# Merge stage of a hybrid RWKV / MoE layer: who begins the loads and stores, and in which order branches and products are taken

**Profile.** The page is one execution under the profiler, slowest core; times in us unless marked ns, Lnnn a source line. Parts: engine busy times, 40 slices in busy tenths (PEclk is TensorE's granted clock), DMA queues, the critical chain, the costliest instruction groups (busy, mean ns, idle before and its releaser), DMA issues. The chain is left out here.

```text
span 3973.8 us, 57271 instructions
## 1 busy us (share of the span) xinstructions
PE 3506.0 (88%) x20775; PEld 2738.0 (69%) x20776; DVE 1693.1 (43%) x3581; ACT 851.7 (21%) x1710; POOL 1279.8 (32%) x1852
## 2 busy tenths in 40 slices
PE   8999999996899999999789879889889949999960
PEld 4677666664799999999688767777778844444430
DVE  2444444443554445444644534434443342222227
ACT  1222222222233333332211111111121101111113
POOL 0333333332455555552222323323332310000013
PEclk9999999997899999999899989999999959999985
DMA  8323222224323333332644734543544444765226
GB/s 290 107 101 106 95 95 89 96 96 147 96 64 97 99 101 102 102 100 70 222 172 178 275 135 151 186 172 141 185 158 155 186 168 165 262 223 188 90 106 217
DMA packets 319589, 574.80 MB, mean 145 GB/s; under 512 B 124447, under 2 KB 220829, under 8 KB 309661
## 3 DMA queue, kind: packets, MB, share of 16 engines
q1 hardware_dynamic: 280732, 496.36, 36.4%
q0 software_dynamic: 11952, 43.52, 3.4%
q10 hardware_dynamic: 26704, 32.12, 2.2%
HBM read 402.29 MB, written 169.64 MB: 144 GB/s over the span
## 5 line engine op out<-in xcount | busy, mean ns | idle before, releaser
L2550 PE MATMUL c_ps<-front 128*128 128x256 f32 (+1 forms) x3200 | 663.9, 370 | 70.2 <-ACT c_s L1888 31.8
L2550 PEld LDWEIGHTS c_ps<-front 128*128 128x128 f32 x3200 | 581.7, 196 | 145.0 <-ACT c_s L1888 33.8
L739 PE MATMUL a_ps<-front,a_hT 128*128 128x512 f32 (+1 forms) x1088 | 416.1, 540 | 3.4 <-DVE a_mix L641 3.4
L3105 PE MATMUL e_ps<-front,e_xT 128*128 x784 | 347.7, 597 | 2.3 <-DVE e_xT L3067 2.3
L733 PE MATMUL a_ps<-a_hT,front 128*128 128x128 f32 x2992 | 344.3, 277 | 2.3 <-ACT a_hT L404 2.3
L733 PEld LDWEIGHTS a_ps<-a_hT,front 128*128 128x128 f32 x2992 | 341.0, 193 | 6.2 <-issue 2.9
L739 PEld LDWEIGHTS a_ps<-front,a_hT 128*128 128x128 f32 x1088 | 204.0, 190 | 199.5 <-issue 187.0
L3105 PEld LDWEIGHTS e_ps<-front,e_xT 128*128 128x128 f32 x784 | 149.5, 191 | 191.8 <-issue 191.7
L963 POOL TENSOR_TENSOR b_tmp<-b_tt,b_ta 128x126 f32<-128x126 f32 (+22 forms) x496 | 192.0, 387 | 246.6 <-DMA b_ta<-s_a 209.0
L2550 PE MATMUL c_ps<-c_ys,front 128*128 128x256 f32 x896 | 216.9, 398 | 44.7 <-DVE c_t L2355 36.2
L2550 PE MATMUL c_ps<-front,c_ms 128*128 128x256 f32 x896 | 203.2, 389 | 45.3 <-ACT c_s L1888 33.7
(11 more groups left out here) (377 smaller groups left out, 5424.7 us busy)
## 6 DMA issues: line engine op xcount, KB each, us to landing
front<-s_ws SPq DMA_DIRECT2D x48, 1792.0 KB, 7.7
front<-in_exp_w SPq DMA_DIRECT2D x48, 1024.0 KB, 10.1
s_ws<-front SPq DMA_DIRECT2D x16, 1792.0 KB, 9.8
s_D<-a_shared SPq DMA_DIRECT2D x34, 768.0 KB, 5.9
front<-s_D SPq DMA_DIRECT2D x34, 768.0 KB, 7.5
s_yr<-e_yo ACTq DMA_DIRECT2D x49, 512.0 KB, 2.6
front<-s_wt SPq DMA_DIRECT2D x6, 3584.0 KB, 11.6
front<-s_A SPq DMA_DIRECT2D x34, 512.0 KB, 6.0
```

Source lines behind the costliest of these rows:

```text
L739: ins = nc.tensor.matmul(ps[:, bank, 0:width], hT[b][:, k, :], win[:, k, c:c + width], start=k == 0, stop=k == KD - 1)
L2550: return nc.tensor.matmul(out, lhsT, rhs, start=start, stop=stop)
L3105: return nc.tensor.matmul(out, lhsT, rhs, start=start, stop=stop)
```

**Starting point.**

| | us |
|---|---|
| median of 3 runs | 3998.41 |
| lowest, highest | 3992.49, 4005.43 |
| the profiled execution | 3975.57 |
| its span | 3973.8 |
| mean granted TensorE clock | 0.934 of full speed |
| merge stage, in the profile | about 1888 to 3216 |

**Computes.**

```python
z = h @ lp['w_in']                      # its last 3 * D_MODEL columns are the gates
g_conv, g_rwkv, g_sgu = jnp.split(jax.nn.sigmoid(gates), 3, axis=-1)
merged = (g_conv * (y_conv @ lp['proj_conv'])     # 256  x 1024
          + g_rwkv * (y_rwkv @ lp['proj_rwkv'])   # 512  x 1024
          + g_sgu * (y_sgu @ lp['proj_sgu']))     # 256  x 1024
x = x + ga1 * (merged @ lp['w_out'])
h = rms_norm(x, lp['norm2_g']) * (1 + sc2) + sh2  # h2 below: the router's and the experts' input
# y_rwkv = ((ya + yb, normalised in each head) * lnx_w + bonus) * g
```

**Patch.**

- Stores of the tiles x and h2, and all loads of y tiles from tile 5 on, are begun by ScalarE instead of SyncE, at other places of the order.
- The middle branch is now the spatial gating (one k block), the last one RWKV (two k blocks); gate weights are swapped to match. The sums of yS are made in two parts, the convolution and gating blocks first.
- In the first w_out set of a group the products of raw quadrants (q 0, 3, 1) come first, those of sums after them.
- The norm of the last two tiles of the group before, their turning and their logits come later by one or two sets. At the start of the stage the first gate product stands ahead of the context, and y tiles are turned later.

```diff
-    for i, w in enumerate((whole[0], whole[1], proj, whole[2])):
+    for i, w in enumerate((whole[0], whole[2], proj, whole[1])):
...
-        PROD = ((0, 0), (5, 1), (6, 2), (1, 0), (4, 3), (2, 4), (3, 5))
+        BANK = {0: 0, 5: 1, 6: 2, 1: 0, 4: 3, 2: 4, 3: 5}
+        PROD, PROD_W = (0, 5, 6, 1, 4, 2, 3), (0, 3, 1, 5, 6, 4, 2)
...
+        def load_y(e, i):
+            if i == 4:
+                e.wait_ge(s["yf_ok"], 1)
+            elif i >= 5:
+                e.wait_ge(s["yT_ps"], 1 if i == 5 else i - 1)
+                e.wait_ge(s["yf_ok"], i)
...
 # SyncE
-                load_y(0)
+                load_y(sp, 0)
                 load_chunk(0, 0, 1)
-                load_y(1)
+                load_y(sp, 1)
+                load_y(sp, 2)
                 sp.dma_start(lnx[:, :], io["rwkv_lnx_w"].partition_broadcast(P)).then_inc(s["lnx_in"], 16)
+                load_chunk(0, 0, 2)
...
-                load_y(2)
-                load_chunk(0, 0, 2)
-                load_y(3)
-                load_y(4)
                 load_cs(0)
+                load_y(sp, 3)
                 load_chunk(0, 0, 3)
+                load_y(sp, 4)
...
-                        if g > 0:
-                            if at == 0:
-                                store_h(4 * g - 4)
-                                store_x(4 * g - 2)
-                                store_x(4 * g - 1)
-                            if at == 1:
-                                store_h(4 * g - 3)
-                            if at == 4:
-                                store_h(4 * g - 2)
-                            if at == 5:
-                                store_h(4 * g - 1)
-                        if at == 6 and not last:
-                            load_y(4 * g + 5)
                         if at == 12:
-                            if not last:
-                                load_y(4 * g + 6)
...
-                        if at == 24 and not last:
-                            load_y(4 * g + 7)
...
-                        if at == 26 and not last:
-                            load_y(4 * g + 8)
                         if at == 27:
-                            store_x(4 * g)
-                            store_x(4 * g + 1)
...
 # ScalarE, tile_square and tile_turned
+                    act.dma_start(scr["x2"][TILES[ti]], x_of(ti)).then_inc(st_x[ti % 4], 16)
...
+                    act.wait_ge(s["h2_ok"], ti + 1)
+                    act.dma_start(scr["h2"][TILES[ti]], h2_of(ti)).then_inc(s["st_h"], 16)
                     act.wait_ge(s["lg_ps"], ti)
...
 # ScalarE, the sets (i = 4 * g + 5)
                         if at == 24:
                             if more:
                                 y_turned(i)
                                 y_turned(i + 1)
+                                load_y(act, i + 2)
...
+                        if more and at == (5 if first else 2):
+                            load_y(act, i)
+                        if more and at == 9:
+                            load_y(act, i + 1)
                         if more and at == 25:
                             y_root(i + 2)
+                        if more and at == 26:
+                            load_y(act, i + 3)
...
 # VectorE
                         if not first and at == 1:
                             dve.wait_ge(s["cs_in"], 128 * (g + 1))
+                            y_sums(g, 0)
+                            tile_norm(4 * g - 3)
+                        if not first and at == 4:
                             dve.wait_ge(s["yT_ok"], 2 * (4 * g + 5))
-                            for k in range(4):
-                                token_sums(yS, g, s["ys_ok"], k)
-                            tile_norm(4 * g - 3)
-                        if not first and at == 2:
+                            y_sums(g, 1)
+                        if not first and at == 4:
                             tile_norm(4 * g - 2)
-                        if not first and at == 4:
+                        if not first and at == 6:
                             tile_norm(4 * g - 1)
...
 # TensorE
-                KBS = ((0,), (1, 2), (3,))
+                KBS = ((0,), (3,), (1, 2))
...
-                    for at, (q, bank) in enumerate(PROD):
+                    for at, q in enumerate(PROD_W if w == 0 else PROD):
...
                         if at == 0:
                             pe.wait_ge(s["ma_ok"], 8 * (g + 1))
-                            product(q, bank, left_, own, range(4), n)
-                        elif at == 1:
+                        if at == 1:
+                            pe.wait_ge(s["pm_ok"], 36 * (g + 1))
+                        if at < 3:
+                            product(q, left_, own, range(4), n)
+                        elif at == 3:
                             pe.wait_ge(s["ms_ok"], 4 * (4 * g + 3))
...
+                gate_set(0, 0, 0, 0, PROD[:1])
                 context(0)
...
                         if first and at < 24:
+                            if at == 2:
+                                turn_y(0)
+                                context(2)
                             c = {0: 1, 1: 2, 2: 3, 4: 4}.get(r)
-                            if at == 1:
-                                turn_y(0)
-                            if c is not None and 4 * j + c < 16:
+                            if c is not None and 4 * j + c < 16 and at != 1:
                                 context(4 * j + c)
...
```

More of the change, by code:

```diff
@@ L1642, in piece, with product_ended @@
             return ring[:, 2 * p * CHUNK:(2 * p + 2) * CHUNK]
+        def product_ended(e, n, q):
+            order = PROD_W if n % SETS == 24 else PROD
+            e.wait_ge(s["p_ps"], 7 * n + order.index(q) + 1)
         def set_ended(e, g, at):
@@ L1684, in y_loaded @@
                 e.wait_ge(y_in[0], 48 * (1 if i == 0 else i - 2))
+        def load_y(e, i):
[4 more added lines that the diff above has]
+                e.wait_ge(s["yf_ok"], i)
+            ya_, yb_, ob_ = y_bufs(i)
+            done = y_in[i if 1 <= i <= 3 else 0]
+            e.dma_start(ya_, scr["Y0"][YTILE[i]]).then_inc(done, 16)
+            e.dma_start(yb_, scr["Y1"][YTILE[i]]).then_inc(done, 16)
+            e.dma_start(ob_.rearrange("p a n -> p (a n)"), scr["O"][YTILE[i]]).then_inc(done, 16)
         def part(i, k):
@@ L1883, in first_copy @@
                 def first_copy(n):
-                    act.wait_ge(s["p_ps"], 7 * n + 1)
+                    product_ended(act, n, 0)
                     if n >= 2:
@@ L1998, in _ @@
                                 x_gate(j, 1)
-                            if r == 1:
-                                if at == 1:
-                                    y_turned(0)
+                            if at == 2:
+                                y_turned(0)
+                            if at == 2 or (r == 1 and j > 0):
                                 x_last_product(j)
@@ L2007, in _ @@
                         if first and at == 2:
+                            y_turned(1)
+                            y_turned(2)
+                        if first and at == 3:
                             y_turned(3)
+                        if first and at == 5:
                             y_turned(4)
@@ L2016, in _ @@
                             y_root(3)
+                        if first and at == 3:
                             y_square(4)
-                            y_turned(1)
-                            y_turned(2)
+                        if first and at == 4:
                             y_root(4)
@@ L2059, in _ @@
                                 tile_turned(4 * g - 3)
-                            if at == 2:
+                            if at == 3:
                                 tile_logits(4 * g - 3)
-                            if at == 3:
+                            if at == 4:
                                 tile_turned(4 * g - 2)
-                            if at == 4:
+                            if at == 6:
                                 tile_logits(4 * g - 2)
-                            if at == 5:
                                 tile_turned(4 * g - 1)
-                            if at == 6:
+                            if at == 7:
                                 tile_logits(4 * g - 1)
@@ L2242, in token_sums, with y_sums @@
                         combine(own, S4, A12, S2, ALU.subtract, done)
+                def y_sums(g, part_):
+                    n, ks = 2 * g + part_, (slice(0, 4, 3), slice(1, 3))[part_]
+                    for at, (to, x, y, op) in enumerate(((S1, A21, A22, ALU.add), (S2, S1, A11, ALU.subtract),
+                                                         (S3, A11, A21, ALU.subtract), (S4, A12, S2, ALU.subtract))):
+                        if at in (1, 3):
+                            dve.wait_ge(s["ys_ok"], 4 * n + at // 2 + 1)
+                        v.tensor_tensor(yS[:, to, ks, :], yS[:, x, ks, :], yS[:, y, ks, :], op).then_inc(s["ys_ok"], 1)
```

(72 more changed lines are left out.)

35 lines of the change are left out of this document (3 added, 32 removed).

**Estimate beforehand.** The merge stage was taken as bound by TensorE, its idle time being kernel time. Savings of 131 + 20 us less 13 and 20 gave 118 us, of which 110 were taken: 3888 us, range 3850 to 3935.

**Outcome.** The edit saved 3.7% of the run time.

| | before | changed |
|---|---|---|
| median, us | 4001.92 (4 runs) | 3854.23 (4 runs) |
| lowest, highest | 3992.49, 4015.19 | 3849.50, 3862.51 |
| ratio, 95% interval | | 0.9631, 0.9597 to 0.9664 |
| span of the profiled execution | 3973.8 | 3847.7 |
| merge stage in that profile | 1328.7 | 1192.9 |

The kernel is 148 us faster by the medians; the forecast was 3888 us, range 3850 to 3935. The stage is measured from the end of the last scan record of TensorE to the end of the last router-logits record. It is 135.8 us shorter. The two profiled executions differ by 126.1 us, because the scan, whose code is the same, happened to end 7.0 us later in the profile after, and the stages behind the merge took 2.6 us longer there. Of 13 later runs of the kernel before, twelve scattered from 3968 to 4015 us; the thirteenth, 4029 us, is counted as a slow run, and the ratios leave it out.

A forecast was written before the change was run, and what follows sets the result against it.

The forecast's parts named there:

- sets 7 and 13: Merge stage: TensorE's waits of 7.01 and 8.83 us, from ScalarE squaring a late-loaded y tile; 31 us counted as saved.
- two context products: Merge stage, first group: TensorE's context waits come from late loads of y tiles 5 and 6; 19 us counted as saved.
- Set 5 and set 3: Merge stage: set 5 waits 9.03 us because VectorE waits for the h2 store; 27 and 8 us counted as saved.
- Set 25: Merge stage: waits 12.96 us because ScalarE squares a late-loaded y tile; 25 us of 34 in three groups counted as saved.
- the product order in w_out: TensorE's wait for sums before w_out: only 5 us saved, since the second raw product still waits for GpSimd.
- The start of the stage: Start of the merge stage: 12 us counted as saved, with the y turn out of the way.
- The tail: End of the merge stage: 4 us counted as saved.
- The slow records after a pause: TensorE runs slow for a moment after a pause; about 15 pauses at 1.5 us give 20 us more.
- The two prices: Merge stage losses: 13 us for adjacent short projection sets (0.8 us in 16 places), 20 us for ScalarE's waits.
- The forecast's case against itself: ScalarE's waits stop TensorE 8 us in some 20 sets, short pair costs 2 us each; 4020 us; chance of slower 0.03.

**Why the prediction was right in its main part, and where it was not.**

**The main cause.** The stage works in four groups of 28 sets, a set being one product of two matrices, which TensorE takes as seven products of quadrants. The merge stage became 135.8 us shorter (1328.7 to 1192.9 us in the profiles), the kernel 148 us faster (4001.92 to 3854.23 us, ratio 0.9631, interval 0.9597 to 0.9664), because pauses of TensorE are gone that came from SyncE's order of work: loads of y tiles stood behind waits for the end of a set, and a norm on VectorE came while a store of h2 that SyncE had begun late was still under way. Two parts of the change are the whole of it. With only the y loads moved to ScalarE the kernel took 3905.63 us and the stage 1246.8 us; with only the norms of the last two tiles (with their shifts, turns and logits) put later by one or two sets 3958.49 us and 1292.0 us; with these two together 3852.47 us and 1192.8 us, the same as with everything. The branch order, the product order, the start of the stage and the stores on ScalarE added nothing that can be seen in the kernel's time; the product order and the start were not measured by themselves, but the kernel without them is as fast. The two parts help each other, 135.9 us together against 81.8 + 36.7: with the norms later but the y loads late, GpSimd waited 12.96 us for a y tile ahead of the shift that TensorE needed, and TensorE 11.8 us in each of two groups.

**The y loads: right.** The forecast counted 31 us at sets 7 and 13 and 19 us at two context products. Sets 7 and 13 no longer wait (31.2 us before), and the context products wait 1.6 us instead of 19.5. The mechanism is the one named: the y tile is loaded late, so its mean and square are late, and the copy of the next set's first product stands behind the square in ScalarE's order. The Trainium skill says in "DMA: Bandwidth & Descriptors", section "Issuing engines are not separate DMA queues", that starting transfers from several engines saves only the issuing sequencer's time, since they run on the same 16 DMA engines. The trace agrees: a y tile's largest part took 6.4 us to land from SyncE's queue before (median) and 6.2 us from ScalarE's after, its two smaller parts 3.7 and 4.8 us before and 5.0 and 5.7 after. The trace also shows what stood ahead of the issue: before, a load left only after set 6 had ended, at 2360.17 us. The 81.8 us of the y loads alone came from that wait, not from the 0.4 us of an issue and not from bandwidth.

**Set 5 and set 3: right in size, wrong in the credit.** The forecast counted 27 and 8 us. These waits (27.4 and 8.8 us in three groups, behind a norm that waited for the store of the tile before) are gone. The forecast gave this to the stores begun by ScalarE. But the changed kernel with the stores back on SyncE took 3851.83 us, and its stage 1193.5 us. Either remedy is enough for set 5: with only the stores moved the stage lost 29.3 us and its wait was gone too, with a wait of 3.24 us left at set 3. The later norms remove both, since they leave the store time to land: with them alone, the last norm came 9.4 us after its store was begun and did not wait. The forecast had not looked at the place of the norm, so that it came out right on these 35 us is in part luck.

**Set 25 and the product order in w_out: 25 + 5 us forecast, 22.3 us measured.** The wait at set 25, the second w_out set, went from 33.65 to 18.09 us in three groups, 15.6 us, and TensorE's wait for the sums in the first w_out set from 11.3 to 4.6 us, 6.7 us. The split misleads. In the kernel with only the y loads and the later norms, and the old product order, set 25 waited 11.50 us, which is 22.15 us saved, close to the forecast of 25, while the wait for the sums was 9.8 us. The new order only moved time from one wait into the next: both waits together are 18.0 us with the old order and 20.7 us with the new one in the first three groups, and in the last group, where no y tile follows, the wait for the sums is 2.0 us instead of 3.3. The step that failed is the 5 us for the product order: the forecast did not ask what ends the next wait. It is the landing of two x tiles, which ScalarE begins behind the y tile while SyncE loads the next group's tokens; GpSimd has to add them before it sums the y tile, and in one group they landed 13.3 us after their issue. The median of their landing went from 9.2 to 12.7 us, and with the y loads alone moved it was 12.4 us.

**The start of the stage: 12 us forecast, 0.7 us measured.** From the end of the scan to the second round it takes 104.9 us before (1887.60 to 1992.49) and 104.2 us after (1894.65 to 1998.80). The 9.4 us wait for the first turned y tile is gone, and smaller ones took its place: 4.2 us for a first copy, 4.9 us for a y tile on GpSimd, 3.4 us for the sums of yS, 2.6 us for the turned tile. In two profiles with the new order this stretch took 104.2 and 102.9 us, in three with the old one 104.9, 104.9 and 102.5 us, so the new order gained nothing that can be told from the scatter. Which load or step sets the new waits was not tried.

**The tail: 4 us forecast, 1.2 us measured** (10.10 to 8.95 us for the same shift; 8.9 us with only the stores moved and 10.5 us in the changed kernel with its stores back on SyncE, so this is what the stores on ScalarE give).

**The slow records after a pause: right.** The forecast took 20 us, for records that run slower just after TensorE has paused. In the products of the merge stage together the busy time fell from 1084.0 to 1059.2 us at the same 4992 records, 24.8 us.

**The two prices: wrong, and the reason that the gain was larger than forecast.** The forecast took off 13 us for two short projection sets side by side and 20 us for waits of ScalarE. With the branch order alone the kernel gave a ratio of 0.9984 (0.9955 to 1.0013), and 112 records of a round took 24.37 us against 24.59 us. The nine operations of 0.42 us start 0.33 to 0.52 us apart, and the lag that VectorE builds up in the pair (its last operation ended 1.9 us after TensorE's last product) is gone in the longer set that follows, where VectorE waits 3.40 us for TensorE. And ScalarE does wait, for the y buffers ahead of the loads in set 9: in group 1 its next copy started 5.0 us after TensorE had begun set 10, and that set took 12.63 us where others take 12.25, 0.4 us.

As terms: the forecast gains of 131 + 20 us came in at about 110 + 25 us, and the 33 us of prices at nothing that can be seen; 118 us forecast, of which 110 were taken without a reason given for the difference, against 136 us in the stage. So the two errors went opposite ways, gains counted some 16 us too high and prices 33 us too high, and the time of 3854 us lies near the lower end of the range. The forecast's case against itself (ScalarE holding up 20 sets by 8 us, the short pair 2 us in 16 places) did not come; its own terms would also give about 4040 us (3998 - 151 + 160 + 32), not the 4020 us that it named. The rest of the 148 us of the medians is not in the stage and is within the scatter of the kernel before.

VectorE through the short pair after the change (group 1), 17 operations from 2282.54 to 2289.39 us, of which four rows, and the first operation of the set that follows:

```profile
2282.54 0.42 DVE L2414 TENSOR_TENSOR c_u<-c_s,c_ps 128x256 f32<-128x256 f32 x1 [3.29 <-ACT c_s L1856]
...
2285.37 0.42 DVE L2494 TENSOR_TENSOR c_u<-c_u,c_ps 128x256 f32<-128x256 f32 x1
2285.70 0.41 DVE L2414 TENSOR_TENSOR c_u<-c_s,c_ps 128x256 f32<-128x256 f32 x1
...
2288.98 0.41 DVE L2494 TENSOR_TENSOR c_u<-c_u,c_ps 128x256 f32<-128x256 f32 x1
2292.79 0.42 DVE L2414 TENSOR_TENSOR c_u<-c_s,c_ps 128x256 f32<-128x256 f32 x1 [3.40 <-PE c_ps L2547]
```

**What to carry to other kernels.**

A transfer that is late may be late only because its issue stands behind an unrelated wait in its engine's order: look at the time of the issue, not at the queue's load, and move the issue to a stream that passes by when the buffer falls free (for 12 y tiles this took 82 us off the stage). Where an engine waits for a store to land before it may write a buffer again, delaying the writer can do as much as speeding the store (36.7 and 29.3 us of the stage, each alone). See what then stands ahead of the delayed work: here it was a late y tile on GpSimd. Before a lag of a helper engine is priced per set, see whether the sets that follow give it back; and before a wait is counted as a gain, see what ends the next one: behind the product order it was a transfer, and next to nothing was kept.

**What the runs showed of the hardware.**

In these traces TensorE's granted clock falls in a long pause and is still low just after it. In the kernel before, around the 9.03 us wait of set 5 (columns: stretch, its length, busy times with the number of instructions of the engines, granted clock, DMA share, GB/s):

```profile
2318.80:2330.90 12.10, 12.10 (x59) 10.65 (x58) 0.84 (x2) 1.32 (x3) 2.85 (x5) 1.00 0.00 0
2332.80:2341.80 9.00, 0.00 (x0) 0.00 (x0) 1.66 (x3) 0.01 (x1) 0.29 (x1) 0.62 0.66 237
2341.80:2346.60 4.80, 4.79 (x15) 3.89 (x16) 3.25 (x9) 1.83 (x6) 2.07 (x1) 0.65 0.00 0
2347.50:2359.60 12.10, 12.10 (x59) 10.65 (x58) 3.19 (x9) 2.53 (x6) 6.84 (x10) 1.00 0.60 196
```

Full speed (2.4 GHz) ahead of the pause, a mean of 0.62 in it, 0.65 in the 4.8 us after it, so that part of this stretch ran at the lower level of 1.2 GHz, and full speed again in the next set: 14 records that took 3.39 us elsewhere took 4.94 us. This wait thus cost more than its own length, 9.03 + 1.55 us. After shorter pauses it went either way: behind 2.69 us of waiting for the sums in group 0, 60 records took 13.22 us, and behind 2.68 us in group 2 the same 60 took 14.68 us.
